# An encoder layer on eight cores: prompt products taken one chunk ahead, modulation pieces at other steps

## The edit

Three things are moved; no arithmetic is added or removed.

- In the gate/up chunks the prompt's products of chunk c+1 follow the sample's products of chunk c, and at chunk 2 both those of 2 and of 3. They now wait for their raw piece themselves. ScalarE takes the prompt's sums of a chunk ahead of four splits instead of between them. The prompt's pairs of the down product come one visit sooner.
- Modulation pieces 10 and 11 are multiplied at step 8 of the key stage, 12 and 13 at step 9, and 14 alone at step 10 (before: 10 alone at 8, 11 and 12 at 9, 13 and 14 at 10). In the head stage pieces 18 to 22 come at heads 7, 9, 11, 13 and 15 (before: 18 to 23 at 5 to 15), and 23 at head 16. The bias rows are loaded ahead of piece 13 and not of piece 14.
- SyncE queues the loads of pieces 18 and 19 and of the first four output pieces ahead of the two rows of group gains, and no longer behind them.

```diff
-    ADA_STEP = {6: (8,), 7: (9,), 8: (10,), 9: (11, 12), 10: (13, 14)}
-    BIAS_AT = (14, 22)
+    ADA_STEP = {6: (8,), 7: (9,), 8: (10, 11), 9: (12, 13), 10: (14,)}
+    BIAS_AT = (13, 22)
...
-    ADA_HEAD = {2: 16, 4: 17} | {5 + 2 * n: 18 + n for n in range(6)}
+    ADA_HEAD = {2: 16, 4: 17} | {7 + 2 * n: 18 + n for n in range(5)} | {16: 23}
...
@@ chunk_prompt (TensorE)
                     n = PIECES_OUT + 4 * c + 2 * pr + a
+                    pe.wait_ge(raw_ready[n % RAWS], 16 * (n // RAWS + 1))
                     for jj in range(2):
...
                 chunk_samples(c, 0)
                 finish_chunk(c - 1)
                 chunk_samples(c, 1)
-                for pr in range(2):
-                    chunk_prompt(c, pr)
+                for d in range(c if c == 2 else c + 1, min(c + 2, CHUNKS)):
+                    for pr in range(2):
+                        chunk_prompt(d, pr)
...
-                if p < early and p % 2 == 1:
-                    for q in (p - 1, p):
+                if p < early and p % 2 == 0:
+                    for q in (p, p + 1):
                         down_prompt(q)
...
@@ loads (SyncE)
+            for n in range(2 * KT + ADA_RING, 2 * KT + 2 * ADA_RING):
+                load_ada(n)
             freed(sp, ("qb", 2))
             freed(sp, ("kt", SLOTS - 1))
+            for n in range(RING // 2):
+                load_piece(n)
             for g, name in enumerate(("grp_norm_a", "grp_norm_b")):
                 sp.dma_start(grp[:, g, :], i[name][0, :].partition_broadcast(P)).then_inc(S["grp_in"], 16)
-            for n in range(2 * KT + ADA_RING, 2 * KT + 2 * ADA_RING):
-                load_ada(n)
-            for n in range(RING // 2):
-                load_piece(n)
...
@@ high parts (ScalarE)
-            pieces_hi(20, 21, 22, 23)
+            pieces_hi(20, 21, 22)
             chunk_second(1)
+            pieces_hi(23)
             for c in range(2, CHUNKS):
                 chunk_first(c)
                 n = AHEAD + 4 * c
-                pieces_hi(n, n + 1)
                 chunk_parts(c)
-                pieces_hi(n + 2, n + 3)
+                pieces_hi(n, n + 1, n + 2, n + 3)
                 chunk_second(c)
...
@@ low parts (VectorE)
-            pieces_lo(20, 21, 22, 23)
+            pieces_lo(20, 21, 22)
             chunk_second(1)
+            pieces_lo(23)
```

## The computation

```python
mod = jax.nn.silu(c) @ w_ada + b_ada                     # 1024 x 6144
sh1, sc1, g1, sh2, sc2, g2 = split(mod, 6)
u = _layer_norm(x) * (1 + sc1) + sh1
h = u @ w_in
# group A: 8 query heads, 2 key heads; group B: 8 latent heads; rotary, softmax over all keys
mix = concat([_rms_norm(o_a, grp_norm_a), _rms_norm(o_m, grp_norm_b)]) @ w_out
x = _layer_norm(alpha * x + g1 * mix, ln1_g, ln1_b)
u2 = _layer_norm(x) * (1 + sc2) + sh2
f = (silu(u2 @ w_gate) * (u2 @ w_up)) @ w_down           # D_FF = 2816
return _layer_norm(alpha * x + g2 * f, ln2_g, ln2_b)
```

## Where the time went without the edit

| what | us |
|---|---|
| time, median of 3 runs (lowest to highest) | 416.88 (416.38 to 418.67) |
| time of the profiled execution | 415.88 |
| span of its slowest core, core 4 (mean granted clock 0.961) | 414.1 |
| spans of cores 1, 3, 6 (clocks 0.969, 0.968, 0.980) | 409.7, 408.1, 409.5 |
| spans of cores 0, 2, 5, 7 (clocks 0.986, 0.979, 0.989, 0.986) | 401.9, 400.8, 398.5, 401.1 |
| core 4: PE busy, VectorE busy, ScalarE busy | 370.2, 290.9, 217.7 |

### One profiled run, no edit

How to read it: one execution, slowest core, us unless ns; L and a number is a source line. 1 busy time by engine, 2 the same in 40 slices (tenths; PEclk the granted TensorE clock), 3 DMA queues, 4 the chain that set the end, 5 groups by cost and what they waited for, 6 DMA issues and landing times.

```text
span 414.1 us, 6300 instructions; the slowest of 8 cores (398.5 to 414.1 us)
## 1 busy us (share of the span) xinstructions
PE 370.2 (89%) x2210; PEld 263.6 (64%) x2210; DVE 290.9 (70%) x519; ACT 217.7 (53%) x458; POOL 59.1 (14%) x155
## 2 busy tenths in 40 slices
PE   0699999989899599799899999798999999999991
PEld 0358655888677286576679885485665676566561
DVE  1758833699947728477776778787987887658837
ACT  1346504795346425456656753366766765638620
POOL 1000000664993601000000200000000020000000
PEclk9999999999999759899999999889999999999997
DMA  6999645841403846973200799503986689899401
GB/s 180 343 335 335 252 150 188 235 196 27 178 2 111 275 148 199 322 268 114 91 0 2 215 295 325 233 0 130 352 316 220 223 301 271 299 282 371 172 2 63
DMA packets 21487, 83.04 MB, mean 201 GB/s; under 512 B 3400, under 2 KB 4168, under 8 KB 18384
## 3 DMA queue, kind: packets, MB, share of 16 engines
q1 hardware_dynamic: 20496, 81.23, 58.5%
q0 software_dynamic: 672, 1.33, 1.2%
q10 hardware_dynamic: 288, 0.07, 0.1%
HBM read 81.95 MB, written 0.67 MB: 200 GB/s over the span
## 4 chain that ended last, share of the span: by engine, by line
PE 67%; DVE 14%; DMA 11%; issue 3%; ACT 2%; POOL 1%; SPq 1%; DVEq 0%; ACTq 0%; POOLq 0%
PE banks L351 12%; PE banks L352 11%; PE banks L353 11%; PE banks L368 7%; DMA w_ada<-in_w_ada 7%; PE banks L398 5%; PE banks L817 5%; PE banks L371 3%; PE banks L683 2%; DMA x_tile<-in_x 2%; DMA ln_quarters<-in_ln_quarters 2%; PE banks L428 1%; PE banks L799 1%; PE banks L777 1%; PE banks L634 1%
## 5 line engine op out<-in xcount | busy, mean ns | idle before, releaser
L1546 DVE TENSOR_TENSOR piece_lo<-piece_raw,piece_hi 128x1024 fp32r<-128x1024 f32 x74 | 88.2, 1221 | 15.0 <-ACT piece_hi L1157 14.3
L1157 ACT ACTIVATE piece_hi<-piece_raw 128x1024 fp32r<-128x1024 f32 x74 | 75.4, 1055 | 9.6 <-DMA piece_raw<-in_w_down 8.2
L398 PE MATMUL banks<-w_ada,silu_c 128*32 128x512 f32 x192 | 28.6, 676 | 5.9 <-DMA w_ada<-in_w_ada 5.9
L351 PE MATMUL banks<-piece_hi,u_t_hi 128*128 128x512 f32 x80 | 33.3, 416 | 0.0
L1145 ACT ACTIVATE probs_t_hi<-banks 128x512 fp32r<-128x512 f32 (+1 forms) x36 | 19.2, 571 | 26.2 <-PE banks L368 26.0
L1506 DVE TENSOR_REDUCE neg_max<-banks 128x1 f32<-128x1024 f32 (+1 forms) x20 | 21.2, 1062 | 14.9 <-PE banks L600 8.2
L352 PE MATMUL banks<-piece_lo,u_t_hi 128*128 128x512 f32 x80 | 31.4, 392 | 0.0
L353 PE MATMUL banks<-piece_hi,u_t_lo 128*128 128x512 f32 x80 | 31.3, 391 | 0.0
L368 PE MATMUL banks<-ident,x_tile 128*128 128x128 f32 x80 | 12.9, 307 | 16.0 <-DVE x_tile L1308 15.9
L368 PEld LDWEIGHTS banks<-ident,x_tile 128*128 128x128 f32 x80 | 10.2, 157 | 22.6 <-issue 19.0
L1521 DVE TENSOR_TENSOR probs_t_lo<-banks,probs_t_hi 128x512 fp32r<-128x512 f32 (+1 forms) x36 | 22.3, 654 | 3.0 <-ACT probs_t_hi L1145 1.8
(11 more groups left out here) (292 smaller groups left out, 874.8 us busy)
## 6 DMA issues: line engine op xcount, KB each, us to landing
w_ada<-in_w_ada SPq DMA_DIRECT2D x24, 1024.0 KB, 7.4
piece_raw<-in_w_gu SPq DMA_DIRECT2D x44, 512.0 KB, 6.6
piece_raw<-in_w_down SPq DMA_DIRECT2D x22, 512.0 KB, 8.3
x_tile<-in_x SPq DMA_DIRECT2D x10, 512.0 KB, 7.8
w_in_raw<-in_w_in SPq DMA_DIRECT2D x8, 592.0 KB, 18.2
piece_raw<-in_w_out SPq DMA_DIRECT2D x8, 512.0 KB, 10.0
gate<-mod_rows POOLq DMA_DIRECT2D x2, 512.0 KB, 8.7
ln_gain_bias<-in_ln_g SPq DMA_DIRECT2D x2, 512.0 KB, 9.5
```

What stands on the lines that cost most here:

```text
L351: pe.matmul(out, a[0], b[0], start=start, stop=False)
L398: ins = pe.matmul(ADA_BANK[g][32 * q:32 * q + 32, :], silu_c[:, row, :], wada[r][:, q * 512:(q + 1) * 512], start=k == 0, stop=k == last)
L1157: act.activation(ring[n % RING][1][:, :], raws[n % RAWS][:, :], ACT.Copy).then_inc(S["w_hi"], 1)
L1546: dve.tensor_tensor(lo[:, :], raw[:, :], hi[:, :], ALU.subtract).then_inc(S["w_lo"], 1)
```

## A guess before measuring

TensorE was taken to bound the gate/up and down products. Core 4's terms, 2.9 + 1 + 1, gave about 5 us, of which 4 us were taken off as other cores may become last: 413.0 us, range 407.0 to 417.8.

## On the chip

Faster: a run takes 1.5% less time than it did.

| what | before | after |
|---|---|---|
| time, median of 4 runs each, us | 416.63 | 410.01 (408.39 to 410.96) |
| ratio | | 0.9853, 95% interval 0.9807 to 0.9899 |
| profiled execution, us | 415.88 | 410.01 |
| span of its slowest core, us | 414.1 (core 4) | 408.2 (core 3) |
| mean span of its 8 cores, us | 405.5 | 405.2 |

The kernel is 1.5% faster. The last two lines say how for these two executions: the mean core hardly moved, and the late cores caught up. Over more executions the mean core may gain too, but less than the slowest: its span is 404.1 us over the four executions of the changed kernel, and 406.0 and 404.9 us in two series of 20 and four of the kernel before. Which core is the last changes from execution to execution: after the change it was core 3, 5, 6 and 7 in turn.

A forecast was written before the change was run, and what follows sets the result against it.

The forecast's parts named there:

- The wait for piece 18 goes: Head stage: piece 18, asked for two heads (some 9 us) later, is there in time; 2.9 us back on core 4.
- Piece 14's wait goes and a new one of about 2 us stands at piece 13: Key stage, steps 9 and 10: piece 14's 2.60 us wait goes, piece 13 lands late, partly covered by VectorE waits; 1 us gain.
- Less time at the lower clock: Less idle time shortens the stretch at granted clock 0.50 (1.2 GHz); perhaps 1 us gain.
- The prompt's products one chunk sooner are worth 0 us: Gate/up and down products: TensorE keeps the same matmuls, and nothing there waits for the raw buffers freed earlier; 0 us.
- The next slowest cores at 409.7 and 409.5 us: Cores behind core 4 have shorter modulation-piece waits, move less, may become last; so 4 us taken off, not about 5.
- The way to the other side: Step 9's new wait holds the clock low (some 4 us), prompt's products stall: 419 us; slower by over 0.5%: chance 0.14.

## Looking back

### Why the prediction was right in direction and size, and where it was not

The forecast was 413.0 us, with 407.0 to 417.8 as its range; 410.01 us was measured, so 6.6 us came where 3.6 to 3.9 us were expected. The main cause of the outcome is that the change takes away two kinds of wait that made different cores last, and the time is that of the last core: TensorE's wait for modulation pieces still being loaded (2.88 us for piece 18 on one core), and its wait for ScalarE's copy of the prompt's sums at gate/up chunk 2 (3.42 us on another). With the modulation pieces moved alone the kernel's ratio was 0.9945, with the gate/up part alone 0.9951, with both 0.9853. In the profile before, the last core (414.1 us) took 91.6 us for its head stage, where after the change no core took over 87.7 us; another core (409.5 us) took 116.6 us for the gate/up and down products, where after it none took over 111.6 us. The product of the single ratios is 0.9896, inside the interval of the whole (0.9807 to 0.9899). How the gain divides between the halves, and whether they help each other beyond their sum, is not settled: the single intervals reach from about 1% of gain to almost none. The forecast's range held, but partly by luck, as a gain that it put at nothing made up for one that did not come.

- **The wait for piece 18 goes (2.9 us): right, and a little small.** Asked for two heads later, the piece was there on every core. Core 4's head stage took 91.6 us, and 87.0 to 87.7 us was the rule on all cores afterwards, some 4 us; behind the old wait of 2.88 us the granted clock had stood at 0.66 from 170 to 175 us, which the forecast did not count. With the heads of these pieces moved alone, this stage took 86.5 to 87.7 us on all cores, and the kernel 413.80 us against 416.36 us, ratio 0.9961 (0.9921 to 1.0001). The Trainium skill, page "DMA: Bandwidth & Descriptors", section "Anatomy of one DMA — SWDGE (gpsimd) path", says that DMA engines do not wait on semaphores, and that such a wait is made by the issuing sequencer before it hands the transfer over. That section is on transfers issued by GpSimd; the trace agrees for these, which SyncE issues: on core 4 the load of piece 18 begins at 159.04 us, and the products of piece 16, whose buffer it takes, end at 158.99 us.
- **Piece 14's wait goes and a new one of about 2 us stands at piece 13 (1 us net): mechanism right in the profile, size off, and no gain by itself.** The new wait was 0.23 us on core 3, and 0.34 us on core 6, and on no core was all waiting for modulation pieces together over 1.7 us, where it had been up to 5.9 us. The first score came at 152.5 us at worst before and at 149.9 us after. The 10.65 us of the estimate was the time of piece 14's load on core 4, from issue to landing, where the median of the 24 loads was 7.4 us; here TensorE had piece 13 9.3 us after it was done with piece 11 (from 123.68 to 132.99 us on core 3). Yet with this part alone the kernel took 416.94 us, ratio 1.0014 (0.9978 to 1.0049): on three of the four cores read TensorE then stood 2.9 to 8.2 us at piece 18. So this term is seen in the first scores and not in a time of its own.
- **Less time at the lower clock (1 us): did not come.** After the change core 3's clock is 0.50 from 140 to 155 us. What the lower clock cost between 130 and 165 us (for each window of 5 us, 5 us times one minus the granted clock) was 8.6 us on the slowest core before and 8.6 us on the slowest after, and 5.3 and 6.2 us in the mean of the eight cores. The waits went, and this stretch stayed.
- **The prompt's products one chunk sooner are worth 0 us, as TensorE waits for nothing there: wrong.** This is the step that failed most. It was read from one core, the slowest, between 320 and 340 us, where it holds. At chunk 2, near 290 us, other cores waited: core 6 of the kernel before for 3.42 us, with 5.3 us more in the stage than after, core 3 for 1.5 us and three others for 0.5 to 0.8 us. With the pieces alone moved, six of eight cores waited there, up to 4.0 us, and the two cores that were last (410.1 us each) had waited 2.8 and 3.8 us. With the gate/up part alone no core waited there, the stage took 111.2 to 111.3 us on all eight, and the kernel 414.68 us, ratio 0.9951 (0.9905 to 0.9996). A late weight piece held ScalarE and VectorE, and a small copy that TensorE needed stood behind that piece and two further splits. With the whole change except TensorE's new order, at most 0.7 us of such waiting was left, on one core, and the stage took 111.4 to 112.7 us; with the whole change except the new order of splits and copy, four cores still waited 1.2 to 2.2 us. So the lines on ScalarE and VectorE, which the forecast did not price at all, did most of this work, as far as one profile of each kernel shows it.
- **The next slowest cores at 409.7 and 409.5 us have shorter waits, move less and may become the last: did not hold.** One of them, core 6, was late by the copy more than by pieces, and 5.3 of the 6.9 us by which it fell (409.5 to 402.6 us) came from that stage. Neither was last after the change: core 3 was in the profile, then 5, 6 and 7 in the other executions. To take a us off for the cores behind the first was sound in form, but the cores behind it gained by the step that had been put at nothing.
- **The way to the other side** (a new wait dropping the clock earlier, the prompt's products stalling at a late raw piece, 419 us) did not come about: the profile of the changed kernel has no core on which TensorE waits for a raw piece. The lower clock did stay for long, but before the change as well. The 419 us were a guess: two costs were named for them, and only one had a size.

The stage of the output product and the norms took 25.2 to 28.2 us after and 23.1 to 25.9 us before, 2.4 us more in the mean, which hid a part of the gain in the two profiles. With the chunk part alone, which changes nothing ahead of that stage, it took 24.3 to 27.3 us, so it varies by itself; whether the change lengthens it stays open.

### What to carry to other kernels

When the time is that of the slowest of several cores, list for every core the length of each stage, not only the rows of the slowest one: a wait that is absent there may be what makes the next core last, and each of two such causes alone shows only a part of its worth. In a program that an engine works through in order, put the small operation that the bound engine waits for ahead of the operations that depend on a load, since one late load holds everything behind it. Where a buffer's next load starts at its last use, spread the uses so that each gap is longer than the slowest load seen on any core; here, with one gap mended alone, the next short one had the wait.

### What the runs showed of the hardware

The same program with the same data sizes gets the same piece at quite different times from core to core: piece 18 was waited for 2.88 us on core 4, 1.47 us on core 1, 0.47 us on core 6, 0.26 us on core 3 and not at all on cores 0, 2, 5 and 7 of the kernel before. With only the key stage's steps moved, its load took 15.57, 10.66 and 10.41 us on cores 0, 1 and 2. It is not one core that is slow: in 31 executions of the kernel before, each of the eight cores was the slowest at least twice.

A single wait of 2 to 4 us on TensorE could cost more than its length. With the pieces moved alone, core 1 waited 4.02 us and its stage was 5.6 us longer than on cores without a wait (117.2 against 111.6 us): the clock was granted at 1.00, 0.82 and 0.84 in the 5 us windows from 285, 290 and 295 us.

```profile
285.00:290.00 5.00, 3.80 (x20) 2.17 (x12) 2.90 (x3) 1.47 (x3) 0.00 (x0) 1.00 0.98 313
290.00:295.00 5.00, 2.18 (x9) 1.99 (x10) 4.49 (x7) 4.66 (x7) 0.00 (x0) 0.82 1.01 335
295.00:300.00 5.00, 5.00 (x27) 2.63 (x27) 3.23 (x6) 2.43 (x5) 0.00 (x0) 0.84 0.31 125
```

The eight products of a modulation piece took 1.94 us where the granted clock was 0.50 (1.2 GHz) and 1.06 us where it was 1.00 (2.4 GHz). The Trainium skill, page "TensorE: Matmul & The Clock Gate", section "What's actually happening", says that a gate passes all or half of the clock's pulses, depending on how busy the array has been; the rows agree with both levels, and above with a fall that comes with an idle stretch.

With the pieces moved alone, a wait of 2.77 us on core 3 cost 2.8 us and no more (114.4 against 111.6 us), so the fall does not follow every wait. A shorter one can bring it: with the whole change except the new order of splits and copy, core 6 waited 2.16 us, the clock was 0.70 in that window, and the stage took 115.8 us, 4.2 us more than 111.6.
